# First attention of a two-layer trunk: queries by plain fp32 matmuls, the keys' low halves on VectorE, transposed copies ahead of the weight splits, a maximum that comes negated

## The chip, the cores and the metric

The kernel runs on the 8 cores of one Trainium2 chip. Each core computes the full sequence as far as later stages need it and in the end its own 64 tokens; there is no exchange between the cores. The metric is device time in microseconds of the slowest core, lower is better. Engines are named TensorE (PE, with its weight loads as PEld), VectorE (DVE), ScalarE (ACT), GpSimd (POOL), and SyncE (SP), which here only issues transfers.

## The reference

Two layers, each wrapped in two half-step SwiGLU networks and a gate. Layer 0 has differential attention, which is what the change is about; layer 1 has a neighbourhood attention.

```python
def diff_attention(h, w_qkv, w_o, q_gain, k_gain, lam_p, subln_gain, t5_table, layer_idx):
    qkv = h @ w_qkv
    q, k, v = jnp.split(qkv, 3, axis=-1)
    q = rmsnorm(q.reshape(B, S, HA, 2, DA), q_gain) * (DA ** -0.5)
    k = rmsnorm(k.reshape(B, S, HA, 2, DA), k_gain)
...
        s = jnp.einsum('bqhcd,bkhcd->bhcqk', qblk, k).astype(jnp.float32)
        s = s + bias[None, :, None]
        a = jax.nn.softmax(s, axis=-1)
        a = a[:, :, 0] - lam * a[:, :, 1]
        return jnp.einsum('bhqk,bkhe->bqhe', a.astype(v.dtype), v)
...
    o = rmsnorm(o, subln_gain) * (1.0 - lambda_init)
    return o.reshape(B, S, HA * 2 * DA) @ w_o
```

There are 8 heads of two components of 64 each, S is 512 and D is 1024. All data are fp32.

## The kernel before

Every weight matrix arrives as a stream of chunks of 128 x 1024 fp32 (512 KB) through a ring; in this part of the program the ring has four slots. A chunk that is not "raw" is split: ScalarE casts it to fp32r (`split_hi`, w_hi), then VectorE or GpSimd subtracts that from the chunk (`low`, w_lo); the set BY_DVE says which chunks VectorE takes. A product is then w_hi by the high and the low half of the activations and w_lo by the high half. On a full row of 512 tokens these are three matmuls (lines 539, 540, 544); on the window of 184 tokens the two halves of the activations lie side by side, so that it is one matmul of 368 columns and one of 184 (532, 533), and the part that belongs to the low half of the activations comes out beside the main one, is copied by ScalarE to a buffer `side` (line 555) and added by VectorE (line 565). A raw chunk is used as it is, by plain fp32 matmuls.

The first attention goes through the heads one after the other; I call a turn of that loop a step, t = 0 to 7, and count it from its first score matmul. TensorE computes in a step the scores of head t in two halves of 92 queries (line 1301), the sum of squares of the output of head t-1 (1388), the keys of head t+2 (24 matmuls), the two groups of transposes (1353), the queries of head t+2, the weighted values (1368), and the sums of squares of the keys and queries of head t+2 (1208, 1209), behind which the scores of the next step stand. Step 6 has a third part of the values in place of keys and queries, step 7 the first part of the output projection.

VectorE adds the bias to the scores and takes their maximum (1312, twice for each half), negates it (1317), and after ScalarE's exponentials (1329) forms the weights (1340 to 1345); then come the output norm of head t-1 (1402), the norm of keys and queries of head t+1 (1236, 1239, 1266), the taking of keys and queries of head t+2 out of PSUM (1251; 565 and 1256), and the low halves of keys and queries of head t+1 (1280, 1282). ScalarE computes the roots for head t+1 in three operations (1225, 1228, 1230), the exponentials, the copies of the transposes (1360), the high halves of keys and queries (1274, 1275), the squares for head t+2 (1220), and copies and squares the output (1378, 1380). Each engine works through its instructions in the order in which they are written; semaphores tie them together. The splits of weight chunks stand in the same queues: ScalarE has one ahead of the roots and one ahead of the output's copy in each step, GpSimd does the subtractions of the whole attention.

SyncE issues the transfers of the chunks in order. A slot is filled again when the low half of its chunk has been computed or, after a raw chunk, when TensorE is done with it.

## Time and profile before

| what | us |
|---|---|
| time, three runs | 1075.84, 1075.85 and 1146.97, median 1075.85 |
| profiled execution | 1081.29 |
| its span on the slowest core | 1079.5 |
| spans of all cores | 1070.0 to 1079.5 |
| busy: TensorE | 1035.4 |
| busy: VectorE | 516.8 |
| busy: ScalarE | 485.9 |
| busy: GpSimd | 213.6 |

The first attention's steps lie at about 440 to 562 us of the span. A page of the profile gives averages over the whole execution; what a step is bound by is read from the chain of waits (what released what, followed back from the last instruction) and from the timeline of each engine.

### The profile page before, as it was taken

What the parts mean: (1) busy time and instruction counts of PE and PEld (TensorE: products, weight loads), DVE (VectorE), ACT (ScalarE), POOL (GpSimd) and SP (SyncE); (2) the same over time, 40 slices, a digit from 0 to 9 for tenths busy, and PEclk for the clock granted to TensorE, in tenths of its full rate; (3) what the DMA queues carried; (4) which work ended last, traced back from release to release, by engine and by line L of the source; (5) the groups of instructions that cost most, each with busy time, mean ns of one, the idle gap of its engine ahead of it and who ended that gap; (6) DMA issues with size and microseconds to landing.
All of it is one profiled execution on the core that took longest, in us unless ns stands there. A gap on an engine that the chain in (4) does not pass through costs nothing.

```text
span 1079.5 us, 14763 instructions; the slowest of 8 cores (1070.0 to 1079.5 us)
## 1 busy us (share of the span) xinstructions
PE 1035.4 (96%) x5658; PEld 843.9 (78%) x5658; DVE 516.8 (48%) x1058; ACT 485.9 (45%) x919; POOL 213.6 (20%) x104
## 2 busy tenths in 40 slices
PE   7999999999999999988998999999999999999996
PEld 5788888888888888766788999999999988365331
DVE  5522222222201123588757899666899755132001
ACT  5433222332323342676746776547866554144101
POOL 0544444443345444423200000000000000000000
PEclk8999999999999999999999999999999989999998
DMA  7433333322343344333336986686877569999997
GB/s 225 120 98 98 96 88 89 98 81 66 84 107 93 94 116 114 94 91 107 88 106 194 306 262 201 178 243 220 280 251 232 152 215 284 332 321 343 321 332 242
DMA packets 58613, 190.62 MB, mean 177 GB/s; under 512 B 6960, under 2 KB 7856, under 8 KB 58544
## 3 DMA queue, kind: packets, MB, share of 16 engines
q1 hardware_dynamic: 56032, 184.41, 55.9%
q10 hardware_dynamic: 2512, 5.28, 1.9%
q8 instruction: 45, 0.74, 0.3%
q14 instruction: 24, 0.20, 0.1%
HBM read 189.40 MB, written 0.26 MB: 176 GB/s over the span
## 4 chain that ended last, share of the span: by engine, by line
PE 80%; DVE 8%; DMA 5%; ACT 3%; issue 2%; POOL 1%; SPq 0%; ACTq 0%; DVEq 0%
PE ps L532 17%; PE ps L540 12%; PE ps L539 12%; PE ps L544 12%; PE ps L533 7%; PE ps L1815 6%; DMA w_raw<-in_w 5%; PE ps L1565 2%; PE ps L935 1%; PE ps L1552 1%; PE ps L1127 1%; PE ps L1129 1%; PE ps L1128 1%; PE ps L1024 1%; DVE neg_max L1317 1%
## 5 line engine op out<-in xcount | busy, mean ns | idle before, releaser
L493 ACT CAST w_hi<-w_raw 128x1024 fp32r<-128x1024 f32 (+1 forms) x252 | 234.1, 945 | 200.4 <-PE ps L544 183.5
L498 POOL TENSOR_TENSOR w_lo<-w_raw,w_hi 128x1024 fp32r<-128x1024 f32 (+2 forms) x96 | 212.0, 2220 | 321.5 <-ACT w_hi L493 321.5
L539 PE MATMUL ps<-x_hi,w_hi 128*128 128x512 f32 x416 | 166.6, 400 | 5.9 <-ACT w_hi L493 5.0
L498 DVE TENSOR_TENSOR w_lo<-w_raw,w_hi 128x1024 fp32r<-128x1024 f32 (+2 forms) x156 | 165.6, 1082 | 7.9 <-ACT w_hi L493 7.8
L540 PE MATMUL ps<-x_lo,w_hi 128*128 128x512 f32 x416 | 166.7, 401 | 0.0
L544 PE MATMUL ps<-x_hi,w_lo 128*128 128x512 f32 x416 | 162.2, 395 | 0.0
L532 PE MATMUL ps<-act_w,w_hi 128*128 128x368 f32 x352 | 101.7, 365 | 2.5 <-DVE w_lo L498 2.5
L532 PE MATMUL ps<-xw,w_hi 128*128 128x368 f32 x352 | 99.6, 359 | 3.7 <-DVE g_win L835 2.5
L532 PE MATMUL ps<-xw_g,w_hi 128*128 128x368 f32 x352 | 99.2, 359 | 1.5 <-DVE g_win L835 1.3
L539 PEld LDWEIGHTS ps<-x_hi,w_hi 128*128 128x128 f32 x416 | 78.5, 189 | 27.9 <-ACT w_hi L493 5.1
L544 PEld LDWEIGHTS ps<-x_hi,w_lo 128*128 128x128 f32 x416 | 78.7, 189 | 19.0
L540 PEld LDWEIGHTS ps<-x_lo,w_hi 128*128 128x128 f32 x416 | 78.7, 189 | 17.9 <-issue 0.2
L533 PE MATMUL ps<-act_w,w_lo 128*128 128x184 f32 x352 | 88.1, 250 | 0.0
L533 PE MATMUL ps<-xw,w_lo 128*128 128x184 f32 x352 | 86.8, 247 | 0.0
L533 PE MATMUL ps<-xw_g,w_lo 128*128 128x184 f32 x352 | 86.7, 246 | 0.0
L555 ACT COPY side<-ps 128x184 f32<-128x184 f32 x112 | 34.6, 309 | 92.9 <-PE ps L533 92.8
L540 PE MATMUL ps<-act_lo,w_hi 128*128 128x512 f32 x176 | 70.2, 399 | 0.0
L532 PEld LDWEIGHTS ps<-act_w,w_hi 128*128 128x128 f32 x352 | 67.8, 193 | 2.7 <-DVE w_lo L498 2.7
L532 PEld LDWEIGHTS ps<-xw,w_hi 128*128 128x128 f32 x352 | 66.1, 188 | 4.6 <-issue 2.9
L539 PE MATMUL ps<-act_hi,w_hi 128*128 128x512 f32 x176 | 69.3, 394 | 0.0
L544 PE MATMUL ps<-act_hi,w_lo 128*128 128x512 f32 x176 | 69.0, 392 | 0.0
L533 PEld LDWEIGHTS ps<-act_w,w_lo 128*128 128x128 f32 x352 | 68.9, 196 | 0.0
(230 smaller groups left out, 1586.4 us busy)
## 6 DMA issues: line engine op xcount, KB each, us to landing
w_raw<-in_w SPq DMA_DIRECT2D x261, 512.0 KB, 6.4
w_raw<-in_w SPq DMA_DIRECT2D x48, 384.0 KB, 4.1
w_raw<-in_w SPq DMA_DIRECT2D x48, 320.0 KB, 3.7
w_spare<-in_w SPq DMA_DIRECT2D x21, 512.0 KB, 18.6
bias_a<-in_bias_a ACTq DMA_DIRECT2D x16, 192.0 KB, 5.4
h<-in_x ACTq DMA_DIRECT2D x4, 512.0 KB, 10.0
bias_b<-in_bias_b SPq DMA_DIRECT2D x1, 736.0 KB, 7.0
gate_row<-in_gate_row SPq DMA_DIRECT2D x2, 128.0 KB, 6.8
```

The source lines that it names most:

```text
L493: act.copy(w_buf[i][1][:, 0:size], w_buf[i][0][:, 0:size]).then_inc(hi_ready, 1)
L498: eng.tensor_tensor(w_buf[i][2][:, 0:size], w_buf[i][0][:, 0:size], w_buf[i][1][:, 0:size].bitcast(F32), ALU.subtract).then_inc(done, 1)
L532: pe.matmul(ps[:, bank, 0:W2], hi, x[:, 0:W2], start=first, stop=False)
L533: return pe.matmul(ps[:, bank, 0:W], lo, x[:, 0:W], start=False, stop=last)
L539: pe.matmul(ps[:, bank, :], hi, x[0], start=first, stop=False)
L540: pe.matmul(ps[:, bank, :], hi, x[1], start=False, stop=False)
L544: return pe.matmul(ps[:, bank, :], lo, x[0], start=False, stop=last)
L555: act.copy(dst, src).then_inc(side_ready, 1)
L935: return pe.matmul(ps[:, bank, 0:W], raw_of(n)[:, b * P:(b + 1) * P], x, start=first, stop=last)
L1024: mm = pe.matmul(ps[:, WO_BANK[m], 0:W], w[:, k * P:(k + 1) * P], o_a[:, k, :], start=k == 0, stop=k == DT - 1)
L1565: pe.matmul(ps[:, first, :], x_f[:, k, 0:P], w, start=k == 0, stop=k == DT - 1)
L1815: mm = pe.matmul(ps[half * O:(half + 1) * O, bank, 0:width], x, raw_of(n)[:, a:a + width], start=first, stop=last)
```

## The change

It has four parts. The query chunks of the first attention become raw, so that their products are eight plain fp32 matmuls each, from a single fp32 copy of the window's activations, with no side copy and no addition. The low halves of the keys' chunks of heads 3 to 7 and of the last two chunks of the values go from GpSimd to VectorE, where `split_lo` stands at the end of each step. On ScalarE the two transposed copies stand one behind the other and the step's split stands behind them, ahead of the high halves of the keys. And the pass over the scores forms bias minus scores with a running minimum, which is the negated maximum at once; the exponential reads with scale -1 and waits for each component by itself. The last part is done in the second attention too.

```diff
+for _t in range(DT):
+    CHUNKS[KQV[0, "kq", _t] + 1] = (DT, True)
+BY_DVE = (set(range(RING)) | set(range(KQV[0, "kq", 3], FIRST["wo", 0]))
+          | set(range(FIRST["in", 1], FIRST["kqv", 1])))
...
-                        pe.wait_ge(xwl_ready, k + 1)
-                    mm = block(pe, WIN, 1, n, k, xw_a[:, k, :], k == 0, k == DT - 1)
+                        pe.wait_ge(xw_ready, k + 1)
+                    mm = pe.matmul(ps[:, 1, 0:W], raw_of(n)[:, k * P:(k + 1) * P], xw_a[:, k, :],
+                                   start=k == 0, stop=k == DT - 1)
...
-                q = qk_a[t % 2][:, S:KQ]
-                side_add(dve, ("q", 0, t), ps[:, 1, 0:W], q)
-                dve.tensor_tensor(rows(q, WIN_C), rows(q, WIN_C), window(inv_rms[:]), ALU.mult
-                                  ).then_inc(x["taken"], 1)
+                dve.wait_ge(chunk_done, n + 2)
+                dve.tensor_tensor(rows(qk_a[t % 2][:, S:KQ], WIN_C), rows(ps[:, 1, 0:W], WIN_C),
+                                  window(inv_rms[:]), ALU.mult).then_inc(x["taken"], 1)
...
                 dve.tensor_tensor_reduce(out=s_a[i][0:QT, c, :], in0=ps[0:QT, 4 + 2 * i + c, :],
-                                         in1=bias[0:QT, :], scale=1.0, scalar=-3e38, op0=ALU.add,
-                                         op1=ALU.max, accum_out=row_max[0:QT, i, c:c + 1]
+                                         in1=bias[0:QT, :], scale=-1.0, scalar=3e38, op0=ALU.add,
+                                         op1=ALU.min, accum_out=neg_max[0:QT, i, c:c + 1]
                                          ).then_inc(x["s_biased"], 1)
-            dve.wait_ge(x["s_biased"], 2 * (2 * t + i + 1))
-            dve.tensor_scalar(neg_max[0:QT, i, :], row_max[0:QT, i, :], -1.0, None, ALU.mult
-                              ).then_inc(x["max_ready"], 1)
...
-            act.wait_ge(x["max_ready"], 2 * t + i + 1)
             for c in range(2):
+                act.wait_ge(x["s_biased"], 2 * (2 * t + i) + c + 1)
                 buf = s_a[i][0:QT, c, :]
-                act.activation(buf, buf, ACT.Exp, bias=neg_max[0:QT, i, c:c + 1],
+                act.activation(buf, buf, ACT.Exp, scale=-1.0, bias=neg_max[0:QT, i, c:c + 1],
...
-        def kq_ahead(t):
-
-            return KQV[0, "kq", 2] + 2 * (t + 1)
+        def chunks_ahead(t):
+
+            if t + 3 < DT:
+                return KQV[0, "kq", t + 3]
+            return N_WO - 1 if t + 1 < DT else N_WIN
...
             for t in range(DT):
-                split_hi(act, min(kq_ahead(t), N_WO - 1))
...
                 turned_a_act(act, t, 0)
-                if t + 2 < DT:
-                    side_q_act(act, t + 2)
                 turned_a_act(act, t, 1)
+                split_hi(act, chunks_ahead(t))
...
-                split_hi(act, min(kq_ahead(t) + 1, N_WO - 1) if t + 1 < DT else N_WIN)
                 output_a_act(act, t)
...
                     qk_low_dve(dve, t + 1)
-            split_lo(dve, N_WIN)
+                split_lo(dve, chunks_ahead(t))
```

Line numbers of the changed kernel differ by up to 12 in these rows. On ScalarE, from the copy of the first transposes of step 1 to the roots for the next head, this stood before (`w_in`: the chunk has landed; `t_done`: the transposes are done; the CAST of w_raw is the split):

```order
L1360 COPY at_a<-ps 128x4x92 [waits t_done_A]
L555 COPY side_89<-ps 128x184 [waits side_used,chunk_done]
L1360 COPY at_a<-ps 128x4x92 [waits t_done_A]
L1274 CAST k_hi<-qk_a_125 128x512 [waits qk_normed_A]
L1275 CAST q_hi<-qk_a_125 128x184
L1220 ACTIVATE sq_a_128<-qk_a_126 128x696 [waits taken_A]
L493 CAST w_hi_67<-w_raw_66 128x1024 [waits chunk_done,w_in3_0]
L1378 COPY o_raw<-ps 128x184 [waits o_normed_A,pv_done_A]
L1380 ACTIVATE o_sq<-o_raw 128x184 [waits o_copied_A]
L493 CAST w_hi_52<-w_raw_51 128x1024 [waits chunk_done,w_in0_0]
L1225 ACTIVATE sq_a_127<-ps,eps 128x696 [waits head_summed_A]
```

And this stands there now:

```order
L1348 COPY at_a<-ps 128x4x92 [waits t_done_A] x2
L494 CAST w_hi_62<-w_raw_61 128x1024 [waits chunk_done,w_in2_0]
L1265 CAST k_hi<-qk_a_124 128x512 [waits qk_normed_A]
L1266 CAST q_hi<-qk_a_124 128x184
L1216 ACTIVATE sq_a_127<-qk_a_125 128x696 [waits taken_A]
L1366 COPY o_raw<-ps 128x184 [waits o_normed_A,pv_done_A]
L1368 ACTIVATE o_sq<-o_raw 128x184 [waits o_copied_A]
L1221 ACTIVATE sq_a_127<-ps,eps 128x696 [waits head_summed_A]
```

One split of two is gone, the other has moved from the place ahead of the roots to the place ahead of the keys' high halves, and the side copy no longer stands between the two transposed copies.

On VectorE, from the taking of the keys at the end of step 1 to the first pass over the scores of step 2, this stood before (`s_done`: the scores are there; the ISA rows are the pass with the reduction and the reading of its result):

```order
L1251 TENSOR_TENSOR qk_a_126<-ps,inv_rms 128x512 [waits chunk_done,qk_lo_ready_A]
L565 TENSOR_TENSOR qk_a_126<-ps,side_89 128x184 [waits side_ready]
L1256 TENSOR_TENSOR qk_a_126<-qk_a_126,inv_rms 128x184 [waits side_used]
L1280 TENSOR_TENSOR k_lo<-qk_a_125,k_hi 128x512 [waits qk_hi_ready_A]
L1282 TENSOR_TENSOR q_lo<-qk_a_125,q_hi 128x184
L1310 MEMSET pace 128x1 [waits s_done_A,bias_a_in0]
L1312 ISA s_a_134,row_max<-ps,bias_a_139 92x512
```

And this stands there now:

```order
L1247 TENSOR_TENSOR qk_a_125<-ps,inv_rms 128x512 [waits chunk_done,qk_lo_ready_A]
L1251 TENSOR_TENSOR qk_a_125<-ps,inv_rms 128x184 [waits chunk_done]
L1271 TENSOR_TENSOR k_lo<-qk_a_124,k_hi 128x512 [waits qk_hi_ready_A]
L1273 TENSOR_TENSOR q_lo<-qk_a_124,q_hi 128x184
L499 TENSOR_TENSOR w_lo_63<-w_raw_61,w_hi_62 128x1024 [waits hi_ready]
L1301 MEMSET pace 128x1 [waits s_done_A,bias_a_in0]
L1303 ISA s_a_133,neg_max<-ps,bias_a_138 92x512
```

The queries are taken in one operation instead of two, and the subtraction for a weight chunk stands between the low half of the queries and the wait for the next scores.

## Rows read from the trace of the kernel before

**Rows 1.** The page: the profiled span, and the granted TensorE clock in 40 slices.

```profile
span 1079.5 us, 14763 instructions; the slowest of 8 cores (1070.0 to 1079.5 us)
...
PEclk8999999999999999999999999999999989999998
```

**Rows 2.** The chain of waits through step 2: start, duration, what.

```profile
469.84 0.89 PE ps L1301 x6
...
470.91 0.67 DVE s_a L1312
...
472.23 1.92 DVE neg_max L1317
...
474.18 0.34 ACT s_a L1329
...
478.70 0.32 DVE o_a L1402
...
482.44 0.27 DVE qk_a L565
...
483.11 0.79 ACT sq_a L1220
...
485.38 0.63 PE ps L1301 x3
```

**Rows 3.** Timeline of GpSimd and ScalarE in step 2: start, duration, engine, line, operation.

```profile
469.36 4.75 POOL L498 TENSOR_TENSOR w_lo<-w_raw,w_hi 128x1024 fp32r<-128x1024 f32 x2 [10.78 <-ACT w_hi L493]
...
469.79 1.03 ACT L493 CAST w_hi<-w_raw 128x1024 fp32r<-128x1024 f32 x1
...
470.73 0.83 ACT L1225 ACTIVATE sq_a<-ps,eps 128x696 f32<-128x696 f32 x1
```

**Rows 4.** Timeline of ScalarE and VectorE in step 6.

```profile
532.06 0.84 ACT L1225 ACTIVATE sq_a<-ps,eps 128x696 f32<-128x696 f32 x1
...
534.61 0.72 ACT L1329 ACTIVATE s_a<-s_a,neg_max 92x512 f32<-92x512 f32 x1
...
534.41 0.17 DVE L1317 TENSOR_SCALAR neg_max<-row_max 92x2 f32<-92x2 f32 x1
...
539.11 0.40 DVE L1402 SCALAR_TENSOR_TENSOR o_a<-o_raw,head_gains,o_sq 128x184 f32<-128x184 f32 x1
```

**Rows 5.** Timeline of TensorE in step 2.

```profile
471.63 0.52 PE L539 MATMUL ps<-x_hi,w_hi 128*128 128x512 f32 x1
...
477.35 0.50 PE L1353 MATMUL ps<-consts,s_a 92*128 92x92 f32 x4
...
479.08 0.41 PE L532 MATMUL ps<-xw_a,w_hi 128*128 128x368 f32 x1
...
482.30 1.51 PE L1368 MATMUL ps<-at_a,v_a 128*128 128x184 f32 x8 [0.77 <-ACT at_a L1360]
```

**Rows 6.** Chain of waits: eight plain fp32 blocks of 184 columns, second attention.

```profile
956.47 2.49 PE ps L1552 x16
```

**Rows 7.** The page's costliest groups: VectorE's subtraction of a chunk.

```profile
L498 DVE TENSOR_TENSOR w_lo<-w_raw,w_hi 128x1024 fp32r<-128x1024 f32 (+2 forms) x156 | 165.6, 1082 | 7.9 <-ACT w_hi L493 7.8
```

**Rows 8.** Timeline of VectorE: idle time ahead of step 2's scores; two operations beside GpSimd.

```profile
470.85 0.06 DVE L1310 MEMSET pace<- 128x1 f32 x1 [2.41 <-PE ps L1301]
...
423.68 5.24 DVE L1266 SCALAR_TENSOR_TENSOR qk_a<-qk_a,head_gains,sq_a 128x512 f32<-128x512 f32 x2
...
442.44 0.83 DVE L1317 TENSOR_SCALAR neg_max<-row_max 92x2 f32<-92x2 f32 x1
```

**Rows 9.** Chain of waits: the query block of head 0, and the values behind it.

```profile
392.19 0.17 PE ps L532
...
394.39 0.26 PE ps L1127
```

**Rows 10.** Chain of waits: the negation in the second attention.

```profile
952.18 0.17 DVE neg_max L1686
```

**Rows 11.** Waits of SyncE's transfers, whole span: us in total, times, longest.

```profile
SPq L2065 <- PE ps L1815: 58.7, 55, 4.2
```

More of the change, by code:

```diff
@@ L116 @@
         _n += {"kq": 2, "k": 1, "q": DT}.get(_what) or V_PARTS[_l][_t][1] // P
-BY_DVE = set(range(RING)) | set(range(FIRST["in", 1], FIRST["kqv", 1]))
+for _t in range(DT):
+    CHUNKS[KQV[0, "kq", _t] + 1] = (DT, True)
+BY_DVE = (set(range(RING)) | set(range(KQV[0, "kq", 3], FIRST["wo", 0]))
+          | set(range(FIRST["in", 1], FIRST["kqv", 1])))
 LO_COUNT, _c = {}, {True: 0, False: 0}
@@ L193 @@
     HI_BEFORE.append(max(_used) if _used else None)
-SIDES = [("q", 0, t) for t in range(DT)]
+SIDES = []
 for _f in (1, 2):
@@ L252, in trunk @@
         lam = place("lam", (P, 8), F32)
-        pace = place("pace", (P, 1), F32)
-        row_max = place("row_max", (P, 2, 2), F32)
+        pace = place("pace", (P, 2), F32)
         neg_max = place("neg_max", (P, 2, 2), F32)
@@ L283, in trunk @@
         ends = [c[0]]
-        xw_a = place("xw_a", (P, DT, W2), F32R, [tail])
-        ends.append(tail + DT * W2 * 4)
+        xw_a = place("xw_a", (P, DT, W), F32, [tail])
+        ends.append(tail + DT * W * 4)
         lam_in = place("lam_in", (P, 4 * DH), F32, [shared + (2 * FT - 1) * S * 4])
@@ L391, in trunk @@
         xl_ready = sem("xl_ready")
-        xwh_ready = sem("xwh_ready")
-        xwl_ready = sem("xwl_ready")
+        xw_ready = sem("xw_ready")
         sum_zero = sem("sum_zero")
@@ L443, in trunk @@
                      "head_summed", "head_root", "head_newton", "qk_normed",
-                     "s_done", "s_biased", "max_ready", "exp_ready", "sum_inv", "a_ready",
+                     "s_done", "s_biased", "exp_ready", "sum_inv", "a_ready",
                      "t_done", "at_ready", "pv_done", "o_copied"]
@@ L596, in norm_act_high @@
             if nu == 1:
-                act.activation(rows(xw_a[:, m, 0:W], WIN_C), window(src), ACT.Identity, scale=gain
-                               ).then_inc(xwh_ready, 1)
+                act.activation(rows(xw_a[:, m, :], WIN_C), window(src), ACT.Identity, scale=gain
+                               ).then_inc(xw_ready, 1)
         def norm_act_square(act, nu, m):
@@ L630, in norm_dve_low @@
                                      op0=ALU.mult, op1=ALU.subtract).then_inc(xl_ready, 1)
-            if nu == 1:
-                dve.wait_ge(xwh_ready, m + 1)
-                dve.scalar_tensor_tensor(out=rows(xw_a[:, m, W:W2], WIN_C), in0=window(src),
-                                         scalar=gain,
-                                         in1=rows(xw_a[:, m, 0:W].bitcast(F32), WIN_C),
-                                         op0=ALU.mult, op1=ALU.subtract).then_inc(xwl_ready, 1)
         def norm_dve_add(dve, nu, m):
@@ L1460, in attention_a_act @@
             split_hi(act, n0 + 3)
-            side_q_act(act, 0)
             head_square_act(act, 0, 0)
@@ L1468, in attention_a_act @@
             qk_high_act(act, 0)
-            side_q_act(act, 1)
             head_square_act(act, 0, 1)
@@ L1679, in bias_max_b_dve @@
             dve.wait_ge(x["s_done"], t + 1)
-            dve.memset(pace[:], 0.0)
+            dve.memset(pace[:, 0:1], 0.0)
             dve.tensor_tensor_reduce(out=s_b[b][:, 0:W], in0=ps[:, 4 + b, 0:W],
-                                     in1=bias_b[:, t, :], scale=1.0, scalar=-3e38, op0=ALU.add,
-                                     op1=ALU.max, accum_out=row_max[:, b, 0:1]
+                                     in1=bias_b[:, t, :], scale=-1.0, scalar=3e38, op0=ALU.add,
+                                     op1=ALU.min, accum_out=neg_max[:, b, 0:1]
                                      ).then_inc(x["s_biased"], 1)
-            dve.wait_ge(x["s_biased"], t + 1)
-            dve.tensor_scalar(neg_max[:, b, 0:1], row_max[:, b, 0:1], -1.0, None, ALU.mult
-                              ).then_inc(x["max_ready"], 1)
         def exps_b_act(act, t):
             x, b = X[1], t % 2
-            act.wait_ge(x["max_ready"], t + 1)
-            act.activation(s_b[b][:, 0:W], s_b[b][:, 0:W], ACT.Exp, bias=neg_max[:, b, 0:1],
+            act.wait_ge(x["s_biased"], t + 1)
+            act.activation(s_b[b][:, 0:W], s_b[b][:, 0:W], ACT.Exp, scale=-1.0,
+                           bias=neg_max[:, b, 0:1],
                            accum_out=row_sum[:, b, 0:1]).then_inc(x["exp_ready"], 1)
```

5 lines of the change are left out of this document (1 added, 4 removed).

## The prediction

> **What bounds the kernel now.** I read the chain of waits first, because each engine's share of busy time is an average over stages that are bound by different things. In the matmul-heavy stages the chain is TensorE's own work, and the change does not touch that. In the steps of the first attention it changes engine several times per step, so I take one step, the third (t = 2), and follow it [rows 2]: from its first score matmul at 469.84 to that of the next step at 485.38 it takes 15.54 us. From the scores the chain goes to VectorE's passes (470.91) and then lies for 1.92 us on the negation of the maximum, an operation on 92 x 2 numbers. Step 6 shows the same operation at 0.17 us [rows 4]. The timeline of GpSimd says what is different [rows 3]: in step 2 it subtracts two weight chunks from 469.36 for 4.75 us, to 474.11, and the negation ends when GpSimd does. That is a stall by a neighbour, not work.
>
> On ScalarE the roots for the next head start at 470.73, since a cast of a weight chunk starts at 469.79 and stands ahead of them [rows 3]. The exponentials come behind the roots. In step 2 they wait for the negation anyway (474.18 in the chain), but this is the wait that would come next.
>
> From 478.70 on, the chain is VectorE alone: the output norm, the norm of the next head, the taking of keys and queries, with the addition of the side copy at 0.27 in it. At 483.11 ScalarE squares, then TensorE sums squares, and the next scores start 2.27 us after the square's start [rows 2]. So TensorE does not set the period today: it goes to the queries' block only at 479.08, although the keys' block had let it reach the transposes at 477.35 [rows 5].
>
> **The change, part by part.** I put a step's first score matmul at zero.
>
> *Negation and split on the front end.* Without the negation and without the cast ahead of the roots, the front of a step looks like step 6, where neither stall occurs [rows 4]: roots at 532.06, exponentials at 534.61, output norm at 539.11, so the output norm comes 7.05 us after the roots' start. Before, the roots started 0.89 after the first score matmul; without the cast they can start with the scores, since both wait for the same sums of squares. I take +0.05, which puts the output norm at +7.1; in step 2 it stood at 478.70 - 469.84 = +8.86. Gain there: 1.76 us. The passes themselves stay as they are: two of 0.67 and 0.60 per half, the same operation with other constants. The profile has no pass with a minimum. If it were slower, the exponentials would hide some of it, since they start only at 534.61 - 532.06 = 2.55 after the roots, when the first pass is done at 470.91 + 0.67 - 469.84 = +1.74: 0.8 us of cover for the first, so I charge nothing.
>
> *The side copy goes.* On VectorE the addition (0.27, with its start 0.29) leaves the chain between output norm and square: 483.11 - 478.70 = 4.41 becomes 4.12. ScalarE's copy was ahead of the second transposed copy and hid behind VectorE's work, so its removal is worth nothing by itself. The square then starts at +7.1 + 4.12 = +11.2, and the next scores at + 2.27 = +13.5.
>
> *The queries as plain fp32.* Eight plain blocks of this very shape took 2.49 us in the second attention [rows 6]; the split form took 394.39 - 392.19 = 2.20 [rows 9]. So this makes TensorE slower by 0.29 per head. Now that the chain is short, does TensorE keep up? The keys' block starts at +1.79 and reaches the transposes at +7.51 [rows 5]. Two groups of four transposes, the first 0.50 with its fill, I estimate at 0.6: +8.1. The queries end at +10.6, and VectorE gets to them at +7.1 + 4.12 - 0.38 = +10.85. The weighted values, half of 2.49, run to +11.85; the sums of squares need the square's end at about +12.0. TensorE is thus just ahead of VectorE everywhere, by 0.15 to 0.25. With TensorE alone and no waits the step would be about 13.25; with one hand-off lost it would be 13.8. I take 13.5: 2.04 us less per step.
>
> *The low halves on VectorE.* One subtraction of a chunk costs it 1.08 [rows 7]. It stands at the end of a step, behind the low half of the queries, ahead of the next scores' pass, where VectorE was idle for 2.41 us [rows 8]: hidden, with 1.3 us to spare. What waits behind it is the next pass over the scores. TensorE needs that low half only behind the next scores. The cast ahead of it moved to the place between the transposed copies and the keys' high halves. There ScalarE had waited for the queries' block; at +8.6 to +9.6 it is done before the norm of the keys releases the high halves (the side addition's 482.44 less the keys' taking, some 0.6 as the passes: +12.0 before, +10.2 now). In step 5 the split covers two chunks: 2.06 us of casts end at about +10.6, and I charge 0.3.
>
> *Transfers.* A query slot is now filled again when its matmuls are done, and SyncE's queue stands still until then; the keys' chunk behind it is cast nearly two steps later. No cost.
>
> *Where the stall could go.* VectorE's first pass in step 2, which reads scores from PSUM, ran its 0.67 in the middle of GpSimd's 4.75 [rows 2, 3], while the negation, which reads and writes SBUF, did not. So the passes are not held up beside GpSimd, and I give the stall's moving to them a small chance (below). The Trainium skill, page SBUF — State Buffer, section Who interferes with whom, says that VectorE and GpSimd share one pair of SBUF ports as an exclusive lock held for a whole instruction, and that a VectorE instruction with at most one SBUF input outside the two-port modes does not contend. By that rule the removal of the negation alone would end the stall even with GpSimd's work left in place, and the step would still come to 13.5; the trace agrees as far as it goes, with 0.67 for a pass beside GpSimd's subtraction.
>
> **The sum.** Five steps (1 to 5) have the 15.54 period. Steps 1 to 4: 4 x 2.04 = 8.16. Step 5: 2.04 - 0.3 = 1.74. Step 0 has a shorter stall, 0.83 [rows 8], so 0.66 goes of it and the side addition's 0.29; the cast ahead of its roots is beside that stall: I take 1.1 in all. Steps 6 and 7 have no stall, no cast and no queries: nothing. Heads 0 and 1 have their query blocks ahead of the steps, on TensorE's own stretch: +0.29 each at most; I take +0.45. In the second attention the negation lies on the chain once, 0.17 with about 0.1 of hand-off [rows 10]: -0.25. Total 8.16 + 1.74 + 1.1 - 0.45 + 0.25 = 10.8 us. The profiled execution took 1081.29 (span 1079.5): 1070.5. It stands 5.4 above the median of the runs, 1075.85, which becomes 1065.0.
>
> Bounds: if TensorE alone set the step (13.25) and step 0 gave 1.3, the gain would be 12.5, time 1063.4. With 14.5 a step, one part of the front end gone and the other standing, 10.8 - 5 x 1.0 = 5.8, time 1070.0.
>
> **The rivals.**
>
> *The ends meet.* Three engines finish a step within 0.25 us of each other, so every hand-off counts; if the roots, or the queries' block, hold the step for another 1.0 us, the time is 1070.0. For: the narrow margins above. Against: step 6 shows the front end without stalls as a whole.
>
> *Given back downstream.* The tail is paced by weight transfers, and an attention that ends earlier would wait longer there: about 1075. Against: SyncE's transfers there wait for TensorE's matmuls (58.7 us in 55 waits [rows 11]), so they start earlier when TensorE does, and the whole tail moves along.
>
> *The stall goes elsewhere.* If the negation's 1.75 us were owed to something other than GpSimd, the next VectorE operation would take it; the cast and the side addition would still go, for some 0.8 a step: about 1072.
>
> *Slower.* VectorE's new subtraction is itself stretched, and the next pass over the scores waits behind it. The worst case in the trace: two operations on SBUF beside GpSimd took 5.24 [rows 8]. It costs from 2.4 us on, and eats the gain of 2.04 from 4.4 on; at 5.24 each of five steps is 0.8 slower than before, and the time 1080. Against: GpSimd has no subtraction left in the steps, and the 156 on VectorE average 1.08.
>
> **How the numbers follow.** Forecast 0.77; the ends meet 0.11; downstream 0.05; elsewhere 0.03; slower 0.04. The likeliest case gives 1065.0. The range runs from the lower bound, less 1.4 for the rounds' spread, 1062.0, to 1071.0, which takes in the first rival and leaves out the others, 0.12 together. Two per cent, about what a measurement of this kernel tells from no change, is 21.5 us. No case comes near it on either side: faster by more 0.01, within 0.97, slower by more 0.02.
>
> **What would show it.** In the profile after: score matmuls of steps 1 to 5 some 13.5 apart; no VectorE operation above 1.3 us in them; roots within 0.1 of the first score matmul; eight query blocks in 2.5 us on TensorE right behind the transposes; idle time of VectorE ahead of the scores at about 1.3 instead of 2.41; the granted clock in the slices of the first attention at 9 tenths or more of full speed as before [rows 1], that is at the upper of its two levels, 2.4 GHz, since all TensorE durations rest on it. The prediction is wrong if the steps stay above 14.5, or if they shrink and the time does not.

## The result and the profile after

The changed kernel took 1056.83 us, median of 4 runs (1055.57 to 1059.03), the kernel before 1075.84 in the same job: ratio 0.983, 95% interval 0.9815 to 0.9846, or 19.0 us less, a gain of under two per cent. The forecast was 10.8 less, 1065.0; the time lies below its range (1062.0 to 1071.0). In the later groups of experiments most executions, those of the kernel before too, had some cores at a granted clock of 0.97, which costs about 10 us in the tail (from the last matmul of the second attention's keys to the end), so there only ratios and stretches on single cores are compared.

The page after, with the answers to [rows 1, 7]:

```profile
span 1053.7 us, 14683 instructions; the slowest of 8 cores (1047.2 to 1053.7 us)
...
PEclk8999999999999999999999999999999999999999
...
L499 DVE TENSOR_TENSOR w_lo<-w_raw,w_hi 128x1024 fp32r<-128x1024 f32 (+2 forms) x163 | 174.1, 1088 | 7.9 <-ACT w_hi L494 7.7
```

The clock is as before. To see where the time went I took first starts of matmuls that mark the borders of stages on each core, and compared their distances (medians of 8 cores, us):

| stretch | before | after | gain | forecast |
|---|---|---|---|---|
| first feed-forward, queries of head 0 | 388.8 | 382.1 | 6.7 | -0.45, with the next row |
| from there to the first scores | 22.1 | 21.7 | 0.4 | |
| first to last score matmul (steps 0 to 6) | 110.5 | 98.5 | 12.0 | 11.0 |
| keys of the second attention | 69.8 | 69.6 | 0.2 | 0.25 |

Together 19.3, beside the 19.0 between the medians of the runs. The rest (later feed-forwards, tail) varies by several us from core to core and execution to execution, in both kernels alike, and shows no change that holds over the runs.

**The steps.** The chain of waits after, from the end of step 1 to the start of step 2 (start, duration, what); it answers to [rows 2]:

```profile
453.53 0.64 PE ps L1341 x8
454.16 2.53 PE ps L1088 x16
456.69 1.25 PE ps L1356 x8
457.95 1.12 PE ps L1204 x2
459.07 0.31 PE ps L1205 x2
459.38 1.56 PE ps L1292 x12
460.94 0.51 PE ps L1376 x2
```

It never leaves TensorE: transposes, queries, weighted values, sums of squares, scores. In [rows 2] the same stretch was VectorE and ScalarE. On this core (core 3) steps 0 to 6 take 13.11, 13.42, 13.43, 13.45, 13.43, 13.59 and 17.22, from first score matmul to first score matmul; before it was 14.25, five times 15.54 and 17.32. On the seven other cores step 6 takes 16.8 now, a gain of 0.5 that the sum did not have. The timeline of the same core answers to [rows 3, 5, 8]; step 1 starts at 445.89, step 2 at 459.31:

```profile
452.81 0.40 DVE L1390 SCALAR_TENSOR_TENSOR o_a<-o_raw,head_gains,o_sq 128x184 f32<-128x184 f32 x1
...
454.00 2.69 PE L1088 MATMUL ps<-xw_a,w_raw 128*128 128x184 f32 x16
...
454.60 1.06 ACT L494 CAST w_hi<-w_raw 128x1024 fp32r<-128x1024 f32 x1
...
457.11 0.78 ACT L1216 ACTIVATE sq_a<-qk_a 128x696 f32<-128x696 f32 x1 [0.18 <-DVE qk_a L1251]
...
457.85 1.22 DVE L499 TENSOR_TENSOR w_lo<-w_raw,w_hi 128x1024 fp32r<-128x1024 f32 x1
...
459.31 0.47 PE L1292 MATMUL ps<-k_hi,q_hi 64*92 64x512 f32 x2
...
459.42 0.84 ACT L1221 ACTIVATE sq_a<-ps,eps 128x696 f32<-128x696 f32 x1 [0.75 <-PE ps L1205]
...
460.39 0.06 DVE L1301 MEMSET pace<- 128x1 f32 x1 [1.32 <-PE ps L1292]
```

Output norm at +6.92 (forecast +7.1), queries at +8.11 (+8.1), square at +11.22 (+11.2), next scores at +13.42 (+13.5), roots 0.11 after the scores (0.05), VectorE idle 1.32 ahead of the passes (1.3).

**The first feed-forward.** Here the change edits no instruction. First and last start of three groups of matmuls on core 3 (line, group, count: ns of one; starts), before:

```profile
L676 PE MATMUL ps<-sum_sq,consts x12: 319/346/592, 28.5 to 901.3; 128*128 128x184 f32 x8, 128*128 128x512 f32 x4
L1208 PE MATMUL ps<-sq_a,consts x16: 590/594/697, 417.3 to 530.5; 128*128 128x512 f32 x16
L544 PE MATMUL ps<-act_hi,w_lo x176: 392/392/392, 262.3 to 384.8; 128*128 128x512 f32 x176
```

and after:

```profile
L671 PE MATMUL ps<-sum_sq,consts x12: 319/344/591, 28.9 to 887.9; 128*128 128x184 f32 x8, 128*128 128x512 f32 x4
L1204 PE MATMUL ps<-sq_a,consts x16: 590/592/697, 411.0 to 512.4; 128*128 128x512 f32 x16
L545 PE MATMUL ps<-act_hi,w_lo x176: 394/394/394, 258.2 to 378.4; 128*128 128x512 f32 x176
```

417.3 - 28.5 = 388.8 becomes 411.0 - 28.9 = 382.1. The last rows tell the pace: 176 groups of three matmuls follow one another without a gap, so 175 x 3 matmuls lie between the starts: 122.5 us, or 0.2333 each, before, and 120.2, or 0.2290, after. The duration of one (392 and 394 ns) doesn't show it: each starts before the one ahead of it has ended. It isn't the clock either. A stretch of 40 us of TensorE (us, busy and count, granted clock, DMA share, GB/s) before and after:

```profile
60.00:100.00 40.00, 40.00 (x173) 1.00 0.33 100
```

```profile
60.00:100.00 40.00, 40.00 (x176) 1.00 0.33 101
```

Busy all the time and at full clock in both, with three matmuls more.

### The profile page after: what moved, and what is told of

The parts are those of the page before. It is cut to its first block, busy times and chain, and to the rows that moved or that the text cites. A ratio compares the mean times of both kernels' runs of the same rounds, so it can differ in the third digit from the quotient of the medians.

```text
span 1053.7 us, 14683 instructions; the slowest of 8 cores (1047.2 to 1053.7 us)
## 1 busy us (share of the span) xinstructions
PE 1022.0 (97%) x5658; PEld 841.6 (80%) x5658; DVE 505.9 (48%) x1025; ACT 478.1 (45%) x903; POOL 178.0 (17%) x89
## 4 chain that ended last, share of the span: by engine, by line
PE 85%; DMA 7%; ACT 3%; DVE 3%; issue 1%; POOL 1%; SPq 0%; ACTq 0%; DVEq 0%
PE ps L533 17%; PE ps L545 13%; PE ps L541 13%; PE ps L540 13%; PE ps L534 7%; DMA w_raw<-in_w 6%; PE ps L1798 5%; PE ps L1550 2%; PE ps L1088 1%; PE ps L930 1%; PE ps L1537 1%; PE ps L1123 1%; PE ps L1125 1%; PE ps L1124 1%; PE ps L1292 1%
## 5 line engine op out<-in xcount | busy, mean ns | idle before, releaser
L494 ACT CAST w_hi<-w_raw 128x1024 fp32r<-128x1024 f32 (+1 forms) x244 | 226.3, 945 | 187.9 <-PE ps L545 174.3
L499 POOL TENSOR_TENSOR w_lo<-w_raw,w_hi 128x1024 fp32r<-128x1024 f32 (+2 forms) x81 | 176.5, 2189 | 252.1 <-ACT w_hi L494 252.1
L499 DVE TENSOR_TENSOR w_lo<-w_raw,w_hi 128x1024 fp32r<-128x1024 f32 (+2 forms) x163 | 174.1, 1088 | 7.9 <-ACT w_hi L494 7.7
L540 PE MATMUL ps<-x_hi,w_hi 128*128 128x512 f32 x416 | 164.4, 395 | 5.9 <-ACT w_hi L494 4.6
L541 PE MATMUL ps<-x_lo,w_hi 128*128 128x512 f32 x416 | 163.9, 394 | 0.0
L533 PE MATMUL ps<-xw,w_hi 128*128 128x368 f32 x352 | 99.4, 359 | 2.7 <-DVE g_win L830 2.5
L533 PE MATMUL ps<-xw_g,w_hi 128*128 128x368 f32 x352 | 99.2, 358 | 1.5 <-DVE g_win L830 1.3
L533 PE MATMUL ps<-act_w,w_hi 128*128 128x368 f32 x352 | 98.9, 358 | 1.4 <-DVE w_lo L499 1.4
L533 PEld LDWEIGHTS ps<-xw_g,w_hi 128*128 128x128 f32 x352 | 66.1, 188 | 1.9 <-issue 1.5
L534 PEld LDWEIGHTS ps<-xw,w_lo 128*128 128x128 f32 x352 | 67.3, 191 | 0.0
```

What stands on the lines that cost most here:

```text
L494: act.copy(w_buf[i][1][:, 0:size], w_buf[i][0][:, 0:size]).then_inc(hi_ready, 1)
L499: eng.tensor_tensor(w_buf[i][2][:, 0:size], w_buf[i][0][:, 0:size], w_buf[i][1][:, 0:size].bitcast(F32), ALU.subtract).then_inc(done, 1)
L533: pe.matmul(ps[:, bank, 0:W2], hi, x[:, 0:W2], start=first, stop=False)
L534: return pe.matmul(ps[:, bank, 0:W], lo, x[:, 0:W], start=False, stop=last)
L540: pe.matmul(ps[:, bank, :], hi, x[0], start=first, stop=False)
L541: pe.matmul(ps[:, bank, :], hi, x[1], start=False, stop=False)
```

## The experiments

What did change under the first feed-forward is where its tensors lie. Tensors are placed one behind another in each partition, and with `row_max` (32 bytes per partition) gone, everything behind it moved down by 32 bytes: `x_hi`, `x_lo`, `act_hi` and `act_lo` from 224 to 192 (start address in bytes, modulo 256). The ring of weights (`w_hi`, `w_lo`) lies ahead of it and stayed at 128. Theory: the place of operands sets TensorE's pace. Rival: something in the edited code does. The measured stretches, medians of 8 cores in us ("feed-forward" and "steps" are the first and third row of the table above), with ratio to before and its interval:

| kernel | feed-forward | steps | ratio |
|---|---|---|---|
| before | 388.8 | 110.5 | 1 |
| changed | 382.1 | 98.5 | 0.983 (0.9815 to 0.9846) |
| 1 changed, gap of 32 | 389.0 | 99.6 | 0.988, from two runs (1063.2, 1063.5), no interval |
| 2 before, 32 lower | 381.8 | 110.0 | 0.993 (0.9908 to 0.9951) |
| 3 changed, x moved | 388.5 | 99.5 | 0.9888 (0.9871 to 0.9905) |
| 4 changed, all on 64 | 382.1 | 98.5 | 0.9811 (0.9783 to 0.9838) |
| 5 changed, gap of 64 | 387.4 | 99.4 | 0.991 (0.9883 to 0.9937) |
| 6 before (32 lower), negation | 381.8 | 104.3 | 0.9897 (0.9862 to 0.9932) |
| 7 changed, low halves on GpSimd | 382.1 | 100.3 | 0.9843 (0.9816 to 0.987) |
| 8 changed, cast first | 382.1 | 100.7 | 0.9915 (0.9884 to 0.9945) |
| 9 changed, x at 64, act at 128 | 385.0 | 99.5 | 0.9866 (0.9791 to 0.9941) |
| 10 changed, weights and x up 64 | 382.1 | 98.5 | 0.9798 (0.9728 to 0.9868) |
| 11 changed, weights up 64 | 378.1 | 99.0 | 0.9796 (0.9734 to 0.9858) |
| 12 changed, split queries | 381.8 | 109.4 | 0.9917 (0.9881 to 0.9953) |
| 13 the same, side copy late | 381.8 | 101.1 | 0.9835 (0.9815 to 0.9855) |
| 14 changed, only weights up 64 | 378.1 | 99.0 | 0.979 (0.9771 to 0.9808) |
| 15 changed, again | 382.1 | 98.5 | 0.9792 (0.9761 to 0.9823) |

### Positions: runs 1 to 5

**1.** The changed kernel with 32 unused bytes where `row_max` stood.

```
         pace = place("pace", (P, 2), F32)
+        gap = place("gap", (P, 8), F32)
         neg_max = place("neg_max", (P, 2, 2), F32)
```

> The changed kernel with 32 unused bytes per partition put where the dropped row_max had stood, so that every tensor behind it (normalised activations, hidden activations, later ring slots) lies again where it lay before. Theory A, addresses: the first feed-forward goes back from 382.1 to about 388.8 us (first sum of squares to the first head sums), the tail from 99.4 to about 101.3, the attention's steps stay at 13.43: 1056.8 + 6.7 + 1.9 = 1065.4. Theory B, the first feed-forward is faster because of what the edits do to the engines' work (GpSimd has 15 subtractions less, ScalarE 16 operations less): nothing changes, 1056.8.

**2.** The kernel before, `pace` kept in a spare column of `row_max`, which moves all that follows 32 bytes down.

```
-        pace = place("pace", (P, 1), F32)
-        row_max = place("row_max", (P, 2, 2), F32)
+        row_max = place("row_max", (P, 2, 3), F32)
+        pace = row_max[:, 0, 2:3]
...
```

> The kernel before, with its one-column scratch tile folded into the tile of the maxima, so that everything behind lies 32 bytes lower, as in the changed kernel; no instruction is added, dropped or moved. Theory A: first feed-forward at 382.1, steps still at 15.5 less what the keys' 24 matmuls gain (0.1 at most, since VectorE bounds them), tail 99.4: 1075.8 - 6.7 - 1.9 = 1067.2. Theory B: 1075.8, nothing changes.

The groups on `act_hi` and `w_lo`, core 3, in run 1:

```profile
L546 PE MATMUL ps<-act_hi,w_lo x176: 392/392/392, 260.6 to 383.1; 128*128 128x512 f32 x176
```

and in run 2:

```profile
L544 PE MATMUL ps<-act_hi,w_lo x176: 392/392/392, 257.4 to 377.6; 128*128 128x512 f32 x176
```

122.5 and 120.2: the pace goes with the 32 bytes, with or without the rest of the change. Run 1 has the old feed-forward and the new steps, run 2 the new feed-forward and the old steps. So the 32 bytes are worth about 7.0 us there (388.8 to 381.8 without the edit, 389.0 to 382.1 with it); the table's 6.7 is that less 0.3, the edit's cost in the queries of head 0. At the old positions the edit gives 10.9 us in the steps, where the sum had 11.0. The tail, which theory A had put at 101.3 and 99.4, did not follow: it is 99.1 in run 1 and 99.2 in run 2.

**3.** The changed kernel with 32 bytes ahead of `x_hi` and 32 behind `x_lo`. **4.** All starts rounded to 64 bytes.

```
+        gap_x = place("gap_x", (P, 8), F32)
         x_hi = place("x_hi", (P, DT, S), F32R)
         x_lo = place("x_lo", (P, DT, S), F32R)
+        gap_s = place("gap_s", (P, 8), F32)
...
```

```
...
-            cur[0] += -(-int(np.prod(shape[1:])) * 4 // 32) * 32
+            cur[0] += -(-int(np.prod(shape[1:])) * 4 // 64) * 64
```

> The changed kernel with 32 unused bytes ahead of x_hi and 32 behind x_lo: the two halves of the normalised full-width activations alone lie 32 bytes off a multiple of 64, all else stays on the multiples that it has in the changed kernel. Theory A1, TensorE reads a 512-column moving operand more slowly when it starts off a multiple of 64 bytes: the products that read x_hi and x_lo go back to the pace before, 0.2333 us each on average, against 0.2288; those that read act_hi and act_lo keep the faster pace. 1056 of the first feed-forward's 1584 wide products read x: + 4.7 us, and the keys and values of the attention + 1.3: about 1062.5. Theory A2, it is not the moving operand but the place of something else (buffers that VectorE, ScalarE or transfers write): 1056.8. Theory B: 1056.8.

> The changed kernel with every tensor's start rounded up to 64 bytes instead of 32; the small statistics and the 512-wide scratch rows, which lie 32 bytes off now, move onto multiples of 64 as well. Theory A1: the matmul operands already lie well, so 1056.8 within the noise. If VectorE's and ScalarE's operands matter too, the first attention's and the norms' vector work gets faster, which is mostly off the chain: some 1055. Theory B: 1056.8.

Run 4 is the changed kernel over again: x and act stayed at 192 there and the weights at 128, so it tests little. In run 3 the matmuls on x slowed as expected, but those on act, at 0 modulo 256 and so on a multiple of 64, slowed as well:

```profile
L547 PE MATMUL ps<-act_hi,w_lo x176: 390/393/404, 263.2 to 385.2; 128*128 128x512 f32 x176
```

122.0, not 120.2 (on two of the eight cores 122.5). A multiple of 64 is not what counts.

**5.** The gap of run 1 with 16 numbers instead of 8: all operands at 0.

> The changed kernel with 64 unused bytes ahead of neg_max; no instruction differs. All operands of the first feed-forward's matmuls start 64 bytes higher than in the changed kernel, at 0 instead of 192 modulo 256 (they stay multiples of 64). Theory A1 (TensorE streams at 0.229 us per 512 columns wherever its moving operand starts at a multiple of 64 bytes): first feed-forward 382 us as in the changed kernel, time about 1057. Rival A2 (64 is not enough: what counts is the position within 128 or 256 bytes, as the operands act_hi and act_lo of the run with x moved hint, which were slow at 0 modulo 512): first feed-forward 388 to 389 us, pace 0.232 to 0.2335, time about 1063.

Feed-forward 387.4, act again 122.0 and on two cores 122.5: the rival A2. Either the operand's own position within 256 bytes sets the pace, or its distance from the weights, which TensorE loads meanwhile.

### Positions against the weights: runs 9 to 11, 14, 15

```
+        gap_w = place("gap_w", (P, 16), F32)
         for i in range(RING):
             triple(i, None)
```

Run 10 has this gap ahead of the weights alone; run 11 a second one of 448 bytes ahead of `neg_max`, run 14 that one ahead of the constants. Run 9 has 128 bytes ahead of `neg_max` and 64 ahead of `act_hi`.

> The changed kernel with unused bytes placed so that x_hi and x_lo start at 64 modulo 256 and act_hi and act_lo at 128; the weights stay at 128. No instruction differs. So far 192 gave a pace of 0.2288 us per matmul of 512 columns, 0 gave 0.2323, 224 gave 0.2333. Theory A3 (what counts is the position within 128 bytes: 64 is good, 0 is not): pace on x 0.2288, on act 0.232 to 0.233. Rival A4 (each position within 256 bytes has a pace of its own): pace on x off 0.2288 by more than 0.001. First feed-forward between 382 and 389 us by the pace on x (two thirds of its matmuls) and on act (one third); time 1057 to 1063.

> The changed kernel with 64 unused bytes ahead of everything: weights at 192 instead of 128 modulo 256, x and act at 0 instead of 192. No instruction differs. Theory A5 (what counts is how the streamed operand stands to the weights, which are read at the same time): the distance is that of the changed kernel, so pace 0.2288, first feed-forward 382, time 1057. Rival A6 (the streamed operand's own position counts): as in the run with 64 bytes between weights and operands, pace 0.2323, first feed-forward 387.4, time about 1062.

> The changed kernel with the weights 64 bytes higher (192 instead of 128 modulo 256) and x and act 512 bytes higher, that is at the same position modulo 512 as in the changed kernel. No instruction differs. Theory A5 (relative position): a pace other than 0.2288, perhaps the 0.2323 of the run with 64 bytes in between. Rival A6 (the streamed operand's own position): pace 0.2288, first feed-forward 382, time 1057.

In run 10 x and act start at 0, as in run 5, and yet the pace is the changed kernel's, 120.2; what it shares with that is the distance.

```profile
L546 PE MATMUL ps<-act_hi,w_lo x176: 392/392/392, 258.7 to 378.9; 128*128 128x512 f32 x176
```

In run 11 they start where the changed kernel has them, and the pace differs. The same group in run 11,

```profile
L547 PE MATMUL ps<-act_hi,w_lo x176: 389/389/389, 256.0 to 375.0; 128*128 128x512 f32 x176
```

and in run 9, where act stands at another place but at the same distance:

```profile
L547 PE MATMUL ps<-act_hi,w_lo x176: 389/389/393, 263.4 to 382.4; 128*128 128x512 f32 x176
```

119.0 in both. A5 holds; A3 falls with run 9, A4 and A6 with runs 10 and 11. By distance of the streamed operand's start from the weights' start, modulo 256, all runs line up:

| distance | act_hi, w_lo, first to last start (us) | us per matmul | runs |
|---|---|---|---|
| 0 | 119.0 | 0.2267 | 9 (act), 11, 14 |
| 64 | 120.1 to 120.2 | 0.2290 | changed, 2, 4, 10 and all runs not named here |
| 96 | 122.5 | 0.2333 | before, 1 |
| 128 | 122.0; 122.5 on two cores of each | 0.2324; 0.2333 | 3 (act), 5 |

The fifth, 192, occurred for x alone (run 9: 173 matmuls in 40 us, as in the kernel before). Modulo 512, distance 0 is 0 in run 9 and 256 in runs 11 and 14, with the same pace. The Trainium skill, page SBUF — State Buffer, section Who interferes with whom, gives TensorE two SBUF read ports, for the streamed operand and for the weights, and calls them independent. By that the distance would not matter; the rows show that it does, by 0.2333 against 0.2267 at full clock, and the measurement decides. What in the memory does it, the runs don't show: a ring slot's raw chunk and its two halves always moved together, so what writes them is not told apart from what TensorE reads.

> The changed kernel with the weights of the ring 64 bytes higher, at 192 modulo 256, and everything behind the ring 512 bytes higher, so that every other tensor keeps its position modulo 512. No instruction differs. Theory A5 (pace goes by the distance of the streamed operand from the weights modulo 256; 0 is the best of the five tried): pace 0.2267, first feed-forward 378.0 instead of 382.1, and, unlike in the run that also moved the constants, steps 98.5 as in the changed kernel; time 4 us below the changed kernel's run of the same call. Rival A7 (the gain is lost again behind, at a transfer): first feed-forward 378, time no better than the changed kernel's.

> The changed kernel unaltered, on the same chip as the run with the weights moved, to compare with it. Both theories: first feed-forward 382.1, steps 98.5, ratio to before 0.983 as measured at first.

The feed-forward is 378.1, as A5 has it, but 0.5 is lost ahead of the first scores and 0.6 in step 6, where A5 had no loss. Both hold blocks of values, in which the weights are streamed and x is loaded; for them distance 0 is the worst of those tried. The times, 0.979 and 0.9792, can't be told apart, which is what A7 had for the time. On the cores that kept a clock of 0.99 or more, run 14 has a mean span of 1050.7 (22 spans) and run 15 1053.8 (28), standard error of each about 0.6: 3.1 us less, a gain that the slowest core doesn't pass on here.

### The parts of the change: runs 6 to 8, 12, 13

**6.** Run 2 with the maximum taken negated in the first attention, and the exponentials reading it as in the changed kernel (scale -1, a wait for each component); casts, copies and subtractions stay.

```
-                                         in1=bias[0:QT, :], scale=1.0, scalar=-3e38, op0=ALU.add,
-                                         op1=ALU.max, accum_out=row_max[0:QT, i, c:c + 1]
+                                         in1=bias[0:QT, :], scale=-1.0, scalar=3e38, op0=ALU.add,
+                                         op1=ALU.min, accum_out=neg_max[0:QT, i, c:c + 1]
...
```

> The kernel before with its tensors 32 bytes lower (as in the run that only moved them: steps 110.0 us from the first to the last score matmul, time 1068) and, in the first attention, the maximum taken negated; casts, low halves and queries as before. Theory B (the stall is the negation's own, and the front end then hangs on the cast ahead of the roots): roots at +0.9, exponentials 2.55 later at +3.4 instead of +4.3, so 0.9 us per step for five steps: steps 105.5, period 14.6, time 1063.5. Rival B1 (the stall moves to the next VectorE operation beside GpSimd): steps 110, time 1068. Rival B2 (the negation was all of it): steps about 101, period 13.8, time 1059.

Period 14.45, 1.09 less than run 2: theory B, a little better than its 0.9. The timeline of core 6 shows a pass over the scores beside GpSimd, not held up:

```profile
472.64 4.76 POOL L498 TENSOR_TENSOR w_lo<-w_raw,w_hi 128x1024 fp32r<-128x1024 f32 x2 [9.69 <-ACT w_hi L493]
...
474.17 0.69 DVE L1312 CUSTOM_DVE_ANT_0 s_a<-ps,bias_a 92x512 f32<-92x512 f32 x1
```

B1 and B2 fall. The chain says what holds the step now:

```profile
471.54 1.03 ACT w_hi L493
472.56 0.22 ACT o_raw L1375
...
473.07 1.04 ACT w_hi L493
474.11 0.74 ACT sq_a L1225
```

Two casts, not one: that of the queries' chunk at the end of a step and that of the keys' chunk at the head of the next, both ahead of the roots.

**8.** The changed kernel with the keys' cast back at the head of a step.

```
             for t in range(DT):
+                split_hi(act, chunks_ahead(t))
                 if t + 1 < DT:
                     head_rsqrt_act(act, 0, t + 1)
...
                 turned_a_act(act, t, 1)
-                split_hi(act, chunks_ahead(t))
```

> The changed kernel with ScalarE's cast of the coming keys' chunk back ahead of the roots of the next head, at the head of a step instead of behind the transposed copies. Theory D (the front end hangs on the roots: they start 0.95 later, and so do the exponentials and all behind them; TensorE, the last in the chain of the changed kernel, covers 0.1 to 0.2 of it): period 14.2 to 14.3 in steps 1 to 5 instead of 13.43, steps 102.5 us, time 1061. Rival D1 (TensorE sets the period and the chain over ScalarE and VectorE has slack): steps 98.5 to 99, time 1057.

Between the two: steps 1 to 4 stay at 13.41 to 13.45 (D1), step 5, which casts two chunks, goes to 15.03 to 15.93 by core (D). On core 1, step 3 and then step 5 (15.03):

```profile
470.87 1.03 ACT L494 CAST w_hi<-w_raw 128x1024 fp32r<-128x1024 f32 x1
471.60 0.47 PE L1292 MATMUL ps<-k_hi,q_hi 64*92 64x512 f32 x2
471.81 0.83 ACT L1221 ACTIVATE sq_a<-ps,eps 128x696 f32<-128x696 f32 x1
...
497.73 1.03 ACT L494 CAST w_hi<-w_raw 128x1024 fp32r<-128x1024 f32 x1
498.46 0.47 PE L1292 MATMUL ps<-k_hi,q_hi 64*92 64x512 f32 x2
...
499.44 1.05 ACT L494 CAST w_hi<-w_raw 128x1024 fp32r<-128x1024 f32 x1 [0.68 <-DMA w_raw<-in_w]
...
500.39 0.84 ACT L1221 ACTIVATE sq_a<-ps,eps 128x696 f32<-128x696 f32 x1
```

One cast fits where ScalarE waits for TensorE's sums of squares anyway. The second delays the roots by 1.7, of which 0.68 is its wait for a transfer (up to 1.58 on other cores), so step 5 prices more than a cast. In step 7 the cast, now ahead of the last exponentials, waited 4.77 us for a transfer on this core; the expectation did not have that place. From the first score matmul of step 7 to the last matmul of the output projection run 8 takes 32.5 us, the changed kernel 25.0 (medians of 8 cores). So most of the time that run 8 loses is lost there, and its ratio says nothing about a cast within a step.

**7.** The changed kernel with the keys' low halves on GpSimd.

```
-BY_DVE = (set(range(RING)) | set(range(KQV[0, "kq", 3], FIRST["wo", 0]))
-          | set(range(FIRST["in", 1], FIRST["kqv", 1])))
+BY_DVE = set(range(RING)) | set(range(FIRST["in", 1], FIRST["kqv", 1]))
```

> The changed kernel with the low halves of the keys' and last values' weights back on GpSimd (one subtraction of some 2.4 us per step, right behind the cast, so about +9.7 to +12.1 of the step). Theory C (GpSimd holds up the VectorE operations that read two operands from SBUF; here the norm of the head and the low halves of keys and queries stand beside it): the keys' low half ends 0.5 to 1.0 later, VectorE saves its own 1.1 behind it; steps 13.5 to 14.4 long, 99 to 103 us in all, time 1057 to 1061.5. Rival C1 (with the negation gone nothing is held up): steps 98.5, time 1056.8. Rival C2 (a pair of operations is stretched to 5 us as once in the kernel before): period above 15, steps above 106, time above 1064.

The steps take 100.3, inside theory C's 99 to 103, but not as C spread them: steps 1 to 4 stay at 13.43 to 13.44, as C1 has it, and step 5 alone pays, with 15.38 instead of 13.59. Core 3, step 1 and step 5:

```profile
455.13 2.50 POOL L498 TENSOR_TENSOR w_lo<-w_raw,w_hi 128x1024 fp32r<-128x1024 f32 x1 [10.96 <-ACT w_hi L493]
...
456.12 0.35 DVE L1250 TENSOR_TENSOR qk_a<-ps,inv_rms 128x184 f32<-128x184 f32 x1
...
456.38 1.79 DVE L1270 TENSOR_TENSOR k_lo<-qk_a,k_hi 128x512 fp32r<-128x512 f32 x1
...
508.85 5.26 POOL L498 TENSOR_TENSOR w_lo<-w_raw,w_hi 128x1024 fp32r<-128x1024 f32 x2 [10.94 <-ACT w_hi L493]
...
511.82 2.49 DVE L1272 TENSOR_TENSOR q_lo<-qk_a,q_hi 128x184 fp32r<-128x184 f32 x1
```

The subtraction of the keys, with both inputs in SBUF, ends just behind GpSimd (458.17 and 457.63; in step 5 that of the queries, 514.31 and 514.11): 1.79 where the changed kernel has 0.68. The taking of the queries, with one input in PSUM, ran its 0.35 beside it. The rule that the prediction drew from the Trainium skill, page SBUF — State Buffer, section Who interferes with whom, agrees in both halves: the 0.35 was not held up, and the 1.79 lasted until GpSimd's whole instruction had ended. TensorE hid the stall in steps 1 to 4 and could not in step 5, where GpSimd subtracts two chunks (5.26).

**12.** The changed kernel with the queries split again (the diff's lines on queries reversed, their low halves on GpSimd, the side copy at its old place). **13.** The same, one line moved:

```
                 turned_a_act(act, t, 0)
-                if t + 2 < DT:
-                    side_q_act(act, t + 2)
                 turned_a_act(act, t, 1)
                 split_hi(act, chunks_ahead(t))
+                if t + 2 < DT:
+                    side_q_act(act, t + 2)
```

> The changed kernel with the queries of the first attention split into high and low halves again: their weights' cast at the end of ScalarE's step and their subtraction on GpSimd, side copy and addition back; keys' cast and subtraction, and the maximum, as in the changed kernel. Theory E (one cast ahead of the roots fits in a gap of ScalarE, as the run with the keys' cast there showed; no VectorE operation that reads two SBUF operands stands beside GpSimd's 2.4 us for long; TensorE saves 0.29 per head and VectorE pays 0.29): period 13.3 to 13.7, steps 98 to 100, time about 1057, so the plain queries alone are worth nothing here once the casts are apart. Rival E1 (the plain queries are what frees the front end): period 14.3 or more, steps above 104, time above 1062.

> The run with split queries, with one line moved: the copy of the queries' low product on ScalarE stands behind the second transposed copy and the keys' cast instead of ahead of both. Theory F (the copy waits for the queries' block, and the second transposed copy, the cast and the keys' halves stand behind it in ScalarE's queue; that is what split queries cost, 1.6 us per step): second transposed copy right behind the first, period 13.4 to 13.9, steps 98 to 101.5 us. Rival F1 (the cost is the second cast at the end of ScalarE's step): period stays at 15.05, steps 109.

Run 12 has a period of 15.05, so E fell; E1's number holds, but not its reason. ScalarE in run 12, core 0:

```profile
473.05 0.31 ACT L556 COPY side<-ps 128x184 f32<-128x184 f32 x1 [2.09 <-PE ps L534]
473.26 0.47 ACT L1358 COPY at_a<-ps 128x368 f32<-128x368 f32 x1
473.61 1.06 ACT L494 CAST w_hi<-w_raw 128x1024 fp32r<-128x1024 f32 x1
...
474.56 0.63 ACT L1275 CAST k_hi<-qk_a 128x512 fp32r<-128x512 f32 x1
```

The side copy waits 2.09 for the queries' block, and the second transposed copy, the cast and the keys' high half stand behind it. Run 13, core 5:

```profile
467.76 0.84 ACT L1358 COPY at_a<-ps 128x368 f32<-128x368 f32 x2 [1.88 <-PE ps L1351]
468.48 1.06 ACT L494 CAST w_hi<-w_raw 128x1024 fp32r<-128x1024 f32 x1
...
470.33 0.31 ACT L556 COPY side<-ps 128x184 f32<-128x184 f32 x1 [0.78 <-PE ps L534]
470.54 0.62 ACT L1275 CAST k_hi<-qk_a 128x512 fp32r<-128x512 f32 x1
```

Period 13.88, 1.17 less by the order of one queue: F. The 0.45 left to the changed kernel is what split queries still cost in a step; the runs don't divide it among the second cast, GpSimd's subtraction and the addition.

## Why the prediction was wrong

**The step that failed** is the first: "In the matmul-heavy stages the chain is TensorE's own work, and the change does not touch that." The first half was read rightly, the second was not. Dropping a 32-byte tile changed the distance between streamed operands and weights from 96 to 64 modulo 256, and TensorE's pace there from 0.2333 to 0.2290 us. The sum had no term for it; it is worth about 7.0 us in the first feed-forward (runs 1 and 2), 0.4 from there to the first scores, and 0.5 to 1.1 in the steps (110.5 to 110.0 in run 2, all of it in step 6; 99.6 to 98.5 between run 1 and the changed kernel, 0.5 in step 6 and 0.1 in each other step). Together that is 8.5 us, and the forecast was short by 8.2. With the distance restored, run 1's 1063.2 and 1063.5 fall inside the range; run 4, with the changed kernel's distances in the same job, took 1056.4 and 1055.3.

**The steps** came out as forecast, 10.9 at equal positions against 11.0: in run 1 step 0 gained 1.0 (forecast 1.1), steps 1 to 4 2.0 each (2.04), and step 5, its two casts on the chain, 1.9 (1.74). **The margins** were off by a hair: it is TensorE, not VectorE, that sets the period, 13.43 (13.52 in run 1) where TensorE alone was put at 13.25. **Heads 0 and 1** cost 0.3 + 0.1 at equal positions (run 1) for 0.45, and the second attention gave 0.2 for 0.25. The rivals did not occur; that of a stretched VectorE is refuted by the 1.22 of the new subtraction.

**Two attributions inside the right sum were wrong.** The cast ahead of the roots was priced as the next wait; one cast there costs nothing (steps 1 to 4 of run 8), and in the kernel before two stood there (run 6). The queries as plain fp32 took away one of them, and were priced as a loss alone. And the side copy's removal, "worth nothing by itself", clears the way for the second transposed copy and for the cast moved behind it: 1.17 per step in that setting (runs 12 and 13). The sum came right all the same because it rested on none of these prices: it took the front end as a whole from step 6.

**The stall** was GpSimd's, as argued. In the trace of before, six of the 16 negations on each core run beside a subtraction of GpSimd; on all eight cores they end 0.02 to 0.03 us behind it, and the ten others take 0.16 to 0.17. It goes with the negation, though GpSimd's work stays (run 6). But "the step would still come to 13.5" with GpSimd's work left is true only as run 7 has it, with the other parts of the change in; the negation alone leaves 14.45.

**Open:** which property of the memory makes the distance count; why blocks of values, with the roles exchanged, want another distance; and the tail, 101.3 in the profile of before and 98 to 103 on single cores at a clock of 0.99 or more in all kernels, which no position explains.

## What to carry to other kernels

An edit that adds or drops a tile moves every tensor placed behind it: compare the addresses of what TensorE streams and loads before calling a stage untouched, and read its pace from the first and last start of a long row of matmuls, as durations of overlapping ones hide it. On an in-order queue, price an instruction by what stands behind it when it waits, and look again at each such price under the other parts of the change. Where two engines may lock each other out, ask which inputs lie in SBUF, though their number does not settle it: the negation, with a single input, was held up too. Removing the victim can be enough without moving the neighbour: with GpSimd's subtraction left in place steps 1 to 4 kept their 13.43 (run 7), step 5 did not.

## What the runs showed of the hardware

TensorE at full clock streamed 512 columns in 0.2267, 0.2290, 0.2324 or 0.2333 us by the distance of the two operands' starts modulo 256 bytes (0, 64, 128, and 96 or 192), 2.9% from best to worst; at 128, two cores of eight had 0.2333. VectorE's subtraction with both inputs in SBUF took 1.79 instead of 0.68 beside GpSimd's 2.50, and the negation, with its one input and its output in SBUF, 1.92 instead of 0.17 beside 4.75; passes with one input in PSUM kept their 0.69.
